# Second mixer's output projection: its blocks between the last attention steps, eight weight buffers, outputs read in three groups

**Profile.** The page is one execution under the profiler, slowest core; times in us unless marked ns, Lnnn a source line. Parts: engine busy times, 40 slices in busy tenths (PEclk is TensorE's granted clock), DMA queues, the critical chain, the costliest instruction groups (busy, mean ns, idle before and its releaser), DMA issues.

```text
span 1371.7 us, 20780 instructions; the slowest of 8 cores (1356.9 to 1371.7 us)
## 1 busy us (share of the span) xinstructions
PE 1262.0 (92%) x8505; PEld 1122.4 (82%) x8505; DVE 624.2 (46%) x1178; ACT 565.6 (41%) x1146; POOL 175.0 (13%) x189
## 2 busy tenths in 40 slices
PE   2799999999989889999999999999788999769996
PEld 2296665778869889999999999998577888669996
DVE  0644644466552762322323221127622565367864
ACT  2534445343454552221222222225433555467765
POOL 1001000100002510000000001102531342020001
PEclk9999999999999999999999999999998999779998
DMA  8815446556423212222222222222234343238874
GB/s 256 268 35 182 154 165 218 195 184 201 165 97 123 78 62 77 77 68 73 76 77 77 74 70 72 80 89 91 79 114 144 133 138 99 66 125 255 259 237 138
DMA packets 49406, 177.38 MB, mean 129 GB/s; under 512 B 5264, under 2 KB 10816, under 8 KB 43936
## 3 DMA queue, kind: packets, MB, share of 16 engines
q1 hardware_dynamic: 38976, 116.65, 27.3%
q0 software_dynamic: 10336, 59.41, 12.5%
HBM read 172.96 MB, written 3.08 MB: 128 GB/s over the span
## 4 chain that ended last, share of the span: by engine, by line
PE 75%; DVE 9%; ACT 5%; DMA 4%; SPq 3%; issue 2%; DVEq 1%; ACTq 0%; POOL 0%; POOLq 0%
PE psum L778 13%; PE psum L779 13%; PE psum L780 13%; PE psum L1221 6%; PE psum L843 4%; PE psum L844 3%; PE psum L845 3%; DMA w_raw<-in_w 3%; PE psum L1222 3%; PE psum L794 2%; SPq L605 2%; DVE w_lo L1687 2%; PE psum L1210 1%; PE psum L1178 1%; ACT w_hi L1281 1%
## 5 line engine op out<-in xcount | busy, mean ns | idle before, releaser
L1687 DVE TENSOR_TENSOR w_lo<-w_raw,w_hi 128x1024 fp32r<-128x1024 f32 (+1 forms) x202 | 247.6, 1234 | 311.8 <-ACT w_hi L1281 311.4
L1281 ACT ACTIVATE w_hi<-w_raw 128x1024 fp32r<-128x1024 f32 (+1 forms) x202 | 207.4, 1034 | 48.3 <-DMA w_raw<-in_w 47.9
L778 PE MATMUL psum<-hm_hi,w_hi 128*128 128x320 f32 x704 | 218.4, 310 | 5.1 <-DVE w_lo L1687 3.0
L780 PE MATMUL psum<-hm_hi,w_lo 128*128 128x320 f32 x704 | 217.5, 309 | 0.0
L779 PE MATMUL psum<-hm_lo,w_hi 128*128 128x320 f32 x704 | 217.5, 309 | 0.0
L778 PEld LDWEIGHTS psum<-hm_hi,w_hi 128*128 128x128 f32 x704 | 132.2, 188 | 6.3 <-DVE w_lo L1687 2.8
L779 PEld LDWEIGHTS psum<-hm_lo,w_hi 128*128 128x128 f32 x704 | 132.2, 188 | 0.2
L780 PEld LDWEIGHTS psum<-hm_hi,w_lo 128*128 128x128 f32 x704 | 132.2, 188 | 0.0
L2064 DVE TENSOR_TENSOR sq_sum<-rstd,psum 128x640 f32<-128x640 f32 x22 | 18.1, 821 | 206.7 <-PE psum L780 206.6
L843 PE MATMUL psum<-h_hi,w_hi 128*128 128x320 f32 (+4 forms) x320 | 108.2, 338 | 2.7 <-DVE h_lo L1692 2.1
L778 PE MATMUL psum<-ff_hi,w_hi 128*128 128x320 f32 x352 | 109.3, 311 | 1.0 <-DVE sq_sum L2064 1.0
(11 more groups left out here) (311 smaller groups left out, 2567.4 us busy)
## 6 DMA issues: line engine op xcount, KB each, us to landing
w_raw<-in_w SPq DMA_DIRECT2D x167, 512.0 KB, 4.4
ada_w<-in_ada POOLq DMA_DIRECT2D x40, 1024.0 KB, 6.0
w_raw<-in_w SPq DMA_DIRECT2D x34, 448.0 KB, 3.7
ada_first_w<-in_ada SPq DMA_DIRECT2D x16, 512.0 KB, 11.5
bias_c<-in_relbias POOLq DMA_DIRECT2D x8, 640.0 KB, 6.5
x_in<-in_x SPq DMA_DIRECT2D x4, 1024.0 KB, 20.0
x<-in_x POOLq DMA_DIRECT2D x1, 2560.0 KB, 13.8
cache_ck<-in_cache_ck POOLq DMA_DIRECT2D x8, 256.0 KB, 3.1
```

The costliest lines, as they stand in the source:

```text
L778: mm(out, tile(w_hi, g, kk), hi, start=first, stop=False)
L780: return mm(out, tile(w_lo, g, kk), hi, start=False, stop=last)
L1281: A(w_hi[t % RING][:, 0:w], w_raw[t % RING][:, 0:w], ACT.Copy).then_inc(S["w_high"], 1)
L1687: V.tensor_tensor(w_lo[t % RING][:, 0:w], w_raw[t % RING][:, 0:w], w_hi[t % RING][:, 0:w].bitcast(F32), ALU.subtract).then_inc(S["w_split" ...
```

**Old kernel.**

- time, median of 3 runs: 1373.76 us (1371.92 to 1374.35)
- profiled execution, its own time: 1374.32 us
- its span, slowest core (core 7): 1371.7 us
- spans of the cores: 1356.9 to 1371.7 us
- TensorE busy: 1262.0 us (92%)
- VectorE / ScalarE / GpSimd busy: 624.2 / 565.6 / 175.0 us
- granted TensorE clock, mean of the cores: 0.969 to 0.974
- core 7: last attention steps, without units: 1165.2 to 1184.7 us
- core 7: output projection on TensorE: 1184.7 to 1203.8 us
- core 7: first scaling by the norm behind it: 1208.3 us
- core 7: first gate block of the feed-forward: 1218.5 us
- core 7: `c_out` of 20 matmuls at clock 1.00 (at 1163.97 us): 1.31 us

**Task.**

```python
def attend(q, k, v, bias, valid, sinks):
    ...
    p = jax.nn.softmax(s, axis=-1)
    ...
    o = jnp.einsum('bhgqk,bkhd->bqhgd', p.astype(v.dtype), v)

def mixer_c(h, j, W, cache):
    q, k, v = jnp.split(h @ W['w_in_c'][j], 3, axis=-1)
    ...
    return out @ W['w_out_c'][j], (new_k, new_v)

def trunk(x, c, caches, W):
    for i in range(DEPTH):
        ...
        x = x + gt1 * rmsnorm(y, g[1])
        h = rmsnorm(x, g[2]) * (1 + sc2) + sh2
        x = x + gt2 * rmsnorm(swiglu(h, i, W), g[3])
```

**Change tried.**

- Three more weight buffers (`SPARES`), in memory that the attention no longer uses or never did, hold tiles 0, 2 and 1 of `out1`; the other five go through the ring. `SLOT`, `PREVIOUS` and `USE` replace the arithmetic by `RING`.
- `mixer1_schedule` puts 42 of the 64 blocks of `out1` between the parts of the last attention steps; 22 follow the last `c_out`. The splits of the tiles come along in ScalarE's and VectorE's order.
- Each output has a bank of its own; the fifth turned block moves to bank 1 in the last steps, the norm's sum to bank 2.
- The outputs are read, added, squared and gated in three groups (2 to 6, 0 and 1, 7); VectorE gates instead of ScalarE, and TensorE adds up the eight squares instead of GpSimd.

```diff
-TILES += [("out1", n) for n in range(KD)]
+OUT1_ORDER = (0, 2, 3, 4, 5, 6, 7, 1)
+SPARES = (0, 2, 1)
+TILES += [("out1", n) for n in OUT1_ORDER]
 TILES += [(n, f) for f in range(NFF) for n in ("gate1", "up1")]
 TILES += [("down1", i) for i in range(3 * KD)]
 TILE = {t: g for g, t in enumerate(TILES)}
+
+
+SLOT, PREVIOUS, USE = [], [], []
+for _t in TILES:
+    _ring = len(SLOT) - sum(s_ >= RING for s_ in SLOT)
+    SLOT.append(RING + SPARES.index(_t[1]) if _t[0] == "out1" and _t[1] in SPARES else _ring % RING)
+    PREVIOUS.append(max((g for g in range(len(SLOT) - 1) if SLOT[g] == SLOT[-1]), default=None))
+    USE.append(sum(s_ == SLOT[-1] for s_ in SLOT))
...
+OUT1 = [(n, k) for pair_ in ((0, 2), (3, 4), (5, 6)) for k in range(7) for n in pair_]
+OUT1 += [(7, k) for k in range(4)] + [(n, 7) for n in (2, 3, 4, 5, 6, 0)] + [(1, k) for k in range(KD)] + [(7, k) for k in range(4, KD)]
+OUT1_AHEAD = {6: 2, 12: 3, 14: 4, 28: 5, 33: 6, 38: 7, 42: 7, 64: 7}
+OUT1_DONE = [n for n, k in OUT1 if k == KD - 1]
+OUT1_GROUPS = [(2, 7), (0, 2), (7, 8)]
+MERGED = 2 * C_STEPS - 6
...
-    for j in range(C_STEPS + 2):
-        now, turns = j < C_STEPS, 1 <= j <= C_STEPS
+    for j in range(C_STEPS):
         many = 4 if j < 2 else 2 - j % 2
-        if now:
-            order.append(("c_score", j))
+        order.append(("c_score", j))
         if j >= 2:
             order.append(("c_out", j - 2))
-        if now:
-            order += [("c_soft", 2 * j), ("c_soft", 2 * j + 1)]
+        order += [("c_soft", 2 * j), ("c_soft", 2 * j + 1)]
         unit(many // 2)
-        if turns:
+        if j == C_STEPS - 2:
+            order.append(("out1", 0, 6))
+        if j == C_STEPS - 1:
+            order.append(("out1", 12, 14))
+        if j:
             order.append(("c_turn", 2 * j - 2))
-        if now:
-            order += [("c_norm", 2 * j), ("c_norm", 2 * j + 1)]
+        order += [("c_norm", 2 * j), ("c_norm", 2 * j + 1)]
         unit(many - many // 2)
-        if turns:
+        if j == C_STEPS - 2:
+            order.append(("out1", 6, 12))
+        if j == C_STEPS - 1:
+            order.append(("out1", 14, 28))
+        if j:
             order.append(("c_turn", 2 * j - 1))
+    order += [("out1", 28, 33), ("c_out", C_STEPS - 2), ("out1", 33, 38), ("c_turn", 2 * C_STEPS - 2), ("out1", 38, 42), ("c_turn", 2 * C_STEPS - 1)]
+    order += [("c_out", C_STEPS - 1), ("out1", 42, len(OUT1))]
...
+        spare_raw = (d.top, H0 + 4 * 4 * MAIN, bias_c_at)
+        spare_hi = (d.top + 4096, H0 + 4 * 4 * MAIN + 4096, bias_s_at)
+        w_raw += [at(f"w_raw{RING + i}", [128, 1024], o) for i, o in enumerate(spare_raw)]
+        w_lo += [at(f"w_lo{RING + i}", [128, 1024], o, F32R) for i, o in enumerate(spare_raw)]
+        w_hi += [at(f"w_hi{RING + i}", [128, 1024], o, F32R) for i, o in enumerate(spare_hi)]
+        assert d.top + 8192 <= XA, (d.top, XA)
...
+        low1, sq_out1 = e.get("low1", [128, KD, TAIL]), e.get("sq_out1", [128, KD, TAIL])
...
-            return buf[g % RING][:, n * k:n * k + n]
+            return buf[SLOT[g]][:, n * k:n * k + n]
...
-            return 6 + (j % 2 if j < 4 else 0)
+            return (6, 7, 6, 7, 2, 6)[j]
...
+            return TILE["out1", OUT1_ORDER[OUT1_AHEAD[b1]]]
...
+        def fifth(i):
+
+            return 1 if i >= MERGED else 2
...
+            if name == "out1":
+                return L["out_pe"][1], OUT1_DONE.index(i) + 1
...
-                if g >= RING:
-                    sp.wait_ge(*tile_used(g - RING))
+                if PREVIOUS[g] is not None:
+                    sp.wait_ge(*tile_used(PREVIOUS[g]))
+                if TILES[g] == ("out1", SPARES[2]):
+                    sp.wait_ge(S["cs_dve"], 4 * 6)
                 if g == 2:
                     sp.dma_start(x_chunk(0), I["x"][:, :, 0:256]).then_inc(x_got[0], 16)
                 w = tile_width(g)
-                sp.dma_start(w_raw[g % RING][:, 0:w], I["w"][g, :, 0:w]).then_inc(w_loaded[g % RING], 16)
+                sp.dma_start(w_raw[SLOT[g]][:, 0:w], I["w"][g, :, 0:w]).then_inc(w_loaded[SLOT[g]], 16)
...
-            for name in ("out", "down"):
-                for n in range(KD - 1):
-                    square_sum(name, 1, n, n == 0, sq_sum[:, 0:TAIL], sq1[n % 2][:, :])
-                if name == "out":
-                    post_scale(4)
-                    pre_add(4, 0, 1, 2, 3)
+            post_scale(4)
+            pre_add(4, 0, 1, 2, 3)
+            for n in range(KD - 1):
+                square_sum("down", 1, n, n == 0, sq_sum[:, 0:TAIL], sq1[n % 2][:, :])
...
+            def out1_total():
+                for i, (n0, n1) in enumerate(OUT1_GROUPS):
+                    pe.wait_ge(L["out_sq"][1], i + 1)
+                    for n in range(n0, n1):
+                        last = mm(psum[:, norm_bank(4), 0:TAIL], ones[:, :], sq_out1[:, n, :], start=n == 2, stop=n == KD - 1)
...
+                if i >= MERGED:
+                    pe.wait_ge(S["co_lo"], i // 2)
                 for s, kn in enumerate(c_blocks(not smp)):
-                    out = psum[0:kn, 7, 128 * s:128 * s + m] if s < 4 else psum[0:kn, 2, 0:m]
+                    out = psum[0:kn, 7, 128 * s:128 * s + m] if s < 4 else psum[0:kn, fifth(i), 128:128 + m]
...
+            def out1(b0, b1):
+                if b0 == 0:
+                    pe.wait_ge(S["cunit_read"], len(CUNITS))
+                for b in range(b0, b1):
+                    n, k = OUT1[b]
+                    g = TILE["out1", n]
+                    if k == 0:
+                        pe.wait_ge(S["w_split"], g + 1)
+                    if all(k > k_ for _, k_ in OUT1[:b]):
+                        pe.wait_ge(S["co_lo"], 2 * k + 2)
+                    if (n, k) == (2, 0):
+                        pe.wait_ge(S["ct_read"], MERGED)
+                    if k == 0 and n in (3, 5):
+                        pe.wait_ge(S["cs_dve"], 2 * C_STEPS - (n == 3))
+                    if k == 0 and n == 7:
+                        pe.wait_ge(S["ct_read"], 2 * C_STEPS)
+                    last = pair_product(psum[:, n], g, k, o1_hl[:, k, :], k == 0, k == KD - 1)
+                    if k == KD - 1:
+                        last.then_inc(L["out_pe"][1], 1)
+
+            parts = dict(cunit=cunit, c_score=c_score, c_turn=c_turn, c_out=c_out, out1=out1)
...
-            pe.wait_ge(S["co_lo"], C_STEPS)
-            for n in range(KD):
-                g = TILE["out1", n]
-                pe.wait_ge(S["w_split"], g + 1)
-                if n >= 6:
-                    pe.wait_ge(L["out_sq"][1], n - 5)
-                for k in range(KD):
-                    last = pair_product(psum[:, n % 6], g, k, o1_hl[:, k, :], k == 0, k == KD - 1)
-                last.then_inc(L["out_pe"][1], 1)
-            post_total(4, L["out_sum"][1], KD - 1)
+            out1_total()
...
+            def out1(b0, b1):
+                split_to(out1_splits(b1))
...
-            tail_out("out", 2, out1_splits)
+
+            def out1_low(i):
+                n0, n1 = OUT1_GROUPS[i]
+                act.wait_ge(L["out_pe"][1], OUT1_DONE.index(n1 - 1) + 1)
+                A(low1[:, n0:n1, :], psum[:, n0:n1, TAIL:2 * TAIL], ACT.Copy).then_inc(L["out_read"][1], 1)
+
+            def out1_square(i):
+                n0, n1 = OUT1_GROUPS[i]
+                act.wait_ge(L["out_add"][1], i + 1)
+                A(sq_out1[:, n0:n1, :], y1[:, n0:n1, :], ACT.Square).then_inc(L["out_sq"][1], 1)
+
+            out1_low(0)
+            out1_low(1)
+            out1_square(0)
+            out1_low(2)
+            out1_square(1)
+            out1_square(2)
             post_root(4)
+            split_to(TILE["up1", 0])
             pre_square(4, 0, 1, 2, 3)
-            split_to(TILE["up1", 1])
+            split_to(TILE["gate1", 1])
...
+            def out1(b0, b1):
+                split_to(out1_splits(b1))
...
-            tail_out("out", out1_splits)
-            dve.wait_ge(S["tail_y"], KD)
+            def out1_add(i):
+                n0, n1 = OUT1_GROUPS[i]
+                dve.wait_ge(L["out_read"][1], i + 1)
+                V.tensor_tensor(y1[:, n0:n1, :], psum[:, n0:n1, 0:TAIL], low1[:, n0:n1, :], ALU.add).then_inc(L["out_add"][1], 1)
+
+            def out1_gate(i):
+                n0, n1 = OUT1_GROUPS[i]
+                dve.wait_ge(L["out_sq"][1], i + 1)
+                for p0, p1, r in TAIL_PIECES:
+                    last = V.tensor_tensor(y1[:, n0:n1, p0:p1], y1[:, n0:n1, p0:p1], post_gate[:, 2, n0:n1, r:r + 1].to_broadcast([128, n1 - n0, p1 - p0]), ALU.mult)
+                last.then_inc(S["tail_y"], 1)
+
+            out1_add(0)
+            out1_add(1)
+            out1_gate(0)
+            out1_add(2)
+            out1_gate(1)
+            out1_gate(2)
+            dve.drain()
             post(4)
-            split_to(TILE["up1", 1])
+            split_to(TILE["gate1", 1])
...
```

(61 more changed lines are left out.)

**Outcome.** Run time went down by 1.0%.

The changed kernel takes 1359.36 and 1361.03 us, 1360.2 us as their mean, where 1361.2 us were predicted; the kernel before has 1370.22 to 1374.35 us. The ratio is 0.9897, with a 95% interval of 0.9874 to 0.992: 1.0% faster, about 14 us.

The account below looks back on a forecast made before the run. TensorE's order of work was taken as the bound in the last attention steps and projection; 14.0 us gained, minus 2.5 for remaining waits, plus 1.0 from groups, gives 12.5 us less: 1361.2 us, range 1357.5 to 1366.5 us.

Parts of the forecast that it names:

- The bound, and the sum of the stretch: Last attention steps and projection, core 7: TensorE's order of work bounds; 24.6 us in place of 38.6, 2.5 us taken back.
- The clock as a gain of its own: Last attention steps and projection: TensorE, no longer idle, should keep full clock; counted with filled waits as 14.0 us less.
- The norm's sum by groups: Behind the projection until the scaling: groups replace GpSimd's running sum, 3.5 us in place of 4.5, 1 us less.
- The second norm and the first blocks "stay as they are": Second norm and feed-forward's first blocks: unchanged, with the same clock fall; weights arrive later but well before they are wanted.
- the sum, 12.5 us: Whole kernel: 14.0 us from the stretch, minus 2.5 for waits that stay, plus 1.0 from the groups.
- On all cores alike: Whole kernel: the 12.5 us gain falls on all cores alike, since each has the same stretch.
- The way to the other side: Last attention steps and projection: all at half clock, 44 us in place of 38.6, ending at 1379 us; slower 0.04.

**Why the prediction was right, and where a step missed.**

The main cause of the gain is the order of TensorE's work: 42 of the projection's 64 blocks fill the waits of the last attention steps, and with the waits filled TensorE keeps its full clock. With all blocks put back behind the last step, and buffers, splits, banks and groups left as in the change, the kernel took 0.9994 of the time before (interval 0.9978 to 1.001), against 0.9897 for the full change. In the traces the attention's last steps and the projection took 38.6 us on core 7 before, 26.65 us after.

- **The bound, and the sum of the stretch.** The prediction said that attention's last steps and the projection, 38.6 us on core 7, would take 24.6 us filled and at full clock, plus 2.5 us of waits that stay: 27.1 us. They took 26.65 us, with 2.22 us of idle time. Attention's own matmuls were estimated at 8 us at full clock; 24.43 us of busy time less 64 x 0.26 = 16.6 us for the blocks leaves 7.8 us. Right.
- **The clock as a gain of its own.** The prediction said that TensorE should keep its full clock, and counted this together with the filled waits as one term, 14.0 us. In the traces, the same 228 matmul records took 30.84 us before and 24.43 us after, at a granted clock of 0.73 and 1.00: 6.4 of the 11.95 us by which the stretch became shorter; the other 5.5 us are idle time. Three runs bear on it. With all blocks behind the last step and thrown-away blocks in every long wait, the stretch took 34.5 us on the core whose clock held, and 35.9 to 37.5 us on the other seven, on which some block of the projection ran at half clock; without the thrown-away blocks it took 39.0 to 40.6 us. The ratio went from 0.9994 to 0.9978, with intervals that overlap. In the changed kernel with only the first gap left unfilled, the clock fell to 0.50 for about 6 us, and the stretch took 3.8 to 5.4 us more, where the moved work alone is 12 x 0.26 = 3.1 us; the ratio rose to 0.9952. Filling only that gap, with nothing moved, brought little: 1.4 us by the medians of the cores (38.7 against 40.1 us), and 0.8 us by the ratio (0.9988), inside its interval. The clock fell in the next gap. So the clock counts, and most of it comes only when the later gaps are filled too. The Trainium skill, TensorE: Matmul & The Clock Gate, section "Part 1: The HAM clock gate (the "warmup" mystery)", says that the clock depends on how busy TensorE has been recently; the traces agree, with 0.62 over attention's steps when TensorE was busy for 11.50 of 20.25 us (all blocks behind them), and 1.00 when it was busy for 24.43 of 26.65 us (the changed kernel).
- **The norm's sum by groups.** From the last block to the scaling by the norm the prediction had 3.5 us in place of 4.5 us, by reading and squaring the outputs in groups; it took 3.55 us. With all blocks put back behind the last step and the groups kept, it took 3.57 us, so this microsecond is not the order's. Right.
- **The second norm and the first blocks "stay as they are".** This step missed. From the scaling to the first gate block it took 11.25 us in place of 10.2 us. The weights were there in time, as predicted, but their splitting had moved: before, the first gate and up tiles were split while the projection's outputs were read, and two splits (2.36 us on VectorE) stood between the scaling and the next norm's scaling; now it is three (4.13 us). Before, the next norm's root was ready 7.6 us after the first scaling, and its own scaling began after 8.3 us, behind the two splits. Now the root is ready after 9.3 us, and VectorE, done with its splits, waits 0.74 us for it. The root is late since GpSimd's last two additions, beside the splits, take 2.80 us. With VectorE made to wait for the additions, these took 1.00 us and the root was ready after 7.5 us, yet the next norm's scaling began only 0.2 us sooner after the first, because the splits now started 1.3 us later and ended last. So what the changed kernel waits for there is the contention of the two engines; whether three splits without it would cost anything, no run shows. The Trainium skill, GPSIMD Engine Reference, section "8. Key points", says that GpSimd shares its SBUF interfaces with VectorE and contends with instructions of two SBUF inputs, which a split is; these two traces agree, with 2.80 us beside the splits and 1.00 us without them. The step's size is 1.05 us, and the sum, 12.5 us, came out (core 7's span fell by 12.4 us) since the stretch gained 0.45 us more than predicted and the rest of core 7's span, from the first gate block on, was 1.35 us shorter. That it met the span within 0.1 us is in part luck; by the ratio the gain is about 14 us. No run explains the 1.35 us, nor the 0.8 us by which the stretch begins later; both are of the size by which cores and executions differ.
- **"On all cores alike".** Nearly: from the first to the last block it is 26.2 us on six cores, and 27.8 us on cores 2 and 6, where the longest matmul of a block took 0.55 to 0.57 us, against 0.42 us on the others: there the clock fell, to between 0.64 and 0.79 over the 3 us stretches around the last `c_out` and the first blocks behind it. In the run in which VectorE waited for the additions, the same projection ran without such a fall on all eight cores, so it comes with the execution.
- **The way to the other side**, the clock at half all through and 1379 us, did not come: on core 7 it was 1.00 from the first block to the last.

**What to carry to other kernels.**

Where independent work stands behind a chain of small dependent steps, put it between them in pieces: it pays twice, by the waits and by the clock of everything that runs there, here 5.5 and 6.4 us. Compare the busy time of the same instructions in both traces beside the idle time; it splits the two. And when early work is moved, look at what it used to cover and what it now runs beside: splits that once hid behind the projection ran beside GpSimd's additions afterwards, and 1 us was given back.

**What the runs showed of the hardware that was not expected.**

- Filling the first gap held the clock at 1.00 only until the next gap, some 4 us later; of the 4 to 6 us expected, 1.4 us were left at the end by the medians of the cores. Holding it is a matter of the whole stretch.
- With filler in every long wait, the same program kept 1.00 on core 2 over 34.5 us, and fell to 0.50 on core 0 just ahead of the projection, in 3 us of which TensorE was busy for 2.57, and the longest idle time in the steps before it was 0.6 us; that cost core 0 3.0 us against core 2. In the changed kernel, with 42 blocks in the waits instead of 30, the clock fell on two cores of eight only, and their stretch was 1.6 us longer.
- Two additions of 128x160 on GpSimd took 2.80 us beside VectorE's tile splits and 1.00 us without them; the three splits took 4.13 and 3.50 us.
